# Transformer layer on eight cores: memory keys moved between the projection's heads, attention sums released in two steps, six query chunks on three bank pairs, and loads reordered

### What does this kernel compute?

```python
h = rms_norm(x, norm_mix_g)
dq, dk, dv, fq, fk, fv, f_logit = split(h @ w_in)   # 4 + 4 heads of 128; q and k RMS-normed
o_diff = A1 @ dv - lam * (A2 @ dv)                  # two softmax maps a head, T5 bias, chunk mask
o_fox = softmax(fq fk^T + cum(log f)[t] - cum(log f)[s]) @ fv
x = x + concat(rms_norm(o_diff), rms_norm(o_fox)) @ w_out
q = rms_norm(rms_norm(x) @ w_cq)                    # 4 heads of 256
k, v = split(rms_norm(mem) @ w_ckv)                 # "memory keys" (normed) and "memory values"
x = x + softmax(q k^T / 16) v @ w_co
# mixture of experts: the best of 4 groups, the best 2 of its 4 experts, each a gated MLP of width 512
x = x + sum over 2 experts: gate * ((silu(t @ w_gate) * (t @ w_up)) @ w_down)
```

### What was edited?

Seven edits.

1. In the projection, the memory keys of heads 0 and 1 come after block 11, those of heads 2 and 3 after block 13, and the memory values after blocks 14 and 15, where all four stood behind block 15. The third quarter of the memory weights goes into the attention's buffer `eta`, the fourth into third 1 once memory keys 0 and 1 are done. Eight conversions are issued after blocks 0, 1, 2, 3, 5, 6, 9 and 13, where they stood after 7 to 14.
2. The attention sums are released in two steps: the three query tiles in banks 4 and 5 first, the fourth (bank 6) after its own copy. The multiplication of the reciprocals by lambda becomes part of the addition of the two maps.
3. The last six query chunks use bank pairs 0, 2 and 4 in turn where all used 2 and 4, and in that stretch the ones-matmul of a chunk (qB) comes after the next chunk's projection (qA), the square (a step qS) after the rsqrt of the chunk before.
4. At the start, the gain of the first norm is loaded before the second row block, the first value weights before the forget weights, the parameters after the first row's norm on ScalarE, and the gain of the memory norm and the routing constants later.
5. At the experts' start the queue issues gu 0, dn 0, gu 1, the four gathers, dn 1, and then gu and dn of 2 and 3, where it issued gu 0 to 3, the gathers, dn 0 to 3.
6. The routing's 0/1 table `A1` moves to `bta`, since dn 0 now lands earlier where it lay.
7. The first half of `w_out` is loaded after memory keys 2 and 3, the second after block 15.

```diff
@@ -140,15 +140,25 @@
              ("cols", 1, 0), ("gate", 0), ("cols", 1, 1)]
-    chunks = [("A", f, tg) for f in range(16) for tg in range(4)] + [("mA", h) for h in range(4)]
+    def head(f):
+        return [("A", f, tg) for tg in range(4)]
+    def memory(k):
+        return [("mA", 2 * k), ("mA", 2 * k + 1)]
+    def values(k):
+        return [("mV", k, 0), ("mV", k, 1)]
+    chunks = sum([head(f) for f in range(12)], []) + memory(0) + head(12) + head(13) + memory(1) + head(14) + values(0) + head(15) + values(1)
     after = {2: [("gate", 1)], 4: [("biasT",)], 8: [("split",)], 12: [("turnk", 0)], 14: [("turnk", 1)], 16: [("turnq", 0)], 18: [("turnq", 1)]}
+    last = None
     for n, st in enumerate(chunks):
         walk.append(st)
-        if n >= 1:
-            walk.append(("B", chunks[n - 1]))
+        if last:
+            walk.append(("B", last))
+        last = st if st[0] != "mV" else None
         walk += after.get(n, [])
-    walk.append(("B", chunks[-1]))
-    return walk + [("mV", half, mt) for half in range(2) for mt in range(2)]
+    return walk
@@ -186,7 +196,8 @@
             walk.append(("res", n, 0))
-        if 0 <= n - 7 < 16:
+        late = n >= NT
+        if 0 <= n - 7 < 16 and not late:
             walk.append(("qB",) + divmod(n - 7, 4))
@@ -194,6 +205,9 @@
             walk.append(("qA",) + divmod(n - 6, 4))
+            if late:
+                walk.append(("qB",) + divmod(n - 7, 4))
+            walk.append(("qS",) + divmod(n - 6, 4))
         if n % 2 == 1 and n // 2 < 48 - sum(CONVERTS):
@@ -355,7 +369,7 @@
     V1 = h2flat[:, 12288:12288 + 3072].rearrange("p (i a) -> p i a", a=2 * NTILE)
-    A1 = mflat[:, 10752:12288].rearrange("p (i a) -> p i a", a=NTILE)
+    A1 = bta[:, 0:1536].rearrange("p (i a) -> p i a", a=NTILE)
@@ -465,6 +480,11 @@
+    def cq_bank(u):
+        return 2 + 2 * (u % 2) if u < NT - 6 else 2 * ((u - (NT - 6)) % 3)
@@ -517,13 +537,9 @@
         load_rows(0, 0)
+        load_gain(0)
         load_rows(0, 1)
-        load_gain(0)
-        load_rows(0, 2)
-        load_rows(0, 3)
-        load_gain(1)
-        e.dma_start(out=rcst[:], in_=rcst_d[:, :]).then_inc(got_rcst.at(by=16), 16)
-        for t in range(4, 10):
+        for t in range(2, 10):
             load_rows(0, t)
@@ -535,8 +551,10 @@
                         in_=bt_d[127:127 + 128 * 1535].rearrange("(p r) -> p r", r=1535)[:, 384 * h:384 * h + 256]).then_inc(got_bias.at(h, by=16), 16)
+        load_gain(1)
         load_rows(1, 0)
         load_rows(1, 1)
+        e.dma_start(out=rcst[:], in_=rcst_d[:, :]).then_inc(got_rcst.at(by=16), 16)
@@ -580,9 +598,9 @@
         e.dma_start(out=half[:], in_=half_d[:, :]).then_inc(got_half.at(by=16), 16)
+        e.dma_start(out=wv[0], in_=wvp_d[0]).then_inc(got_wv[0].at(by=16), 16)
         e.dma_start(out=wfb[:], in_=wf_d[:, :]).then_inc(got_wf.at(by=16), 16)
-        for i in range(2):
-            e.dma_start(out=wv[i], in_=wvp_d[i]).then_inc(got_wv[i].at(by=16), 16)
+        e.dma_start(out=wv[1], in_=wvp_d[1]).then_inc(got_wv[1].at(by=16), 16)
         e.memset(vaug[:, :, :, 128:130], 1.0).then_inc(v_one.at(), 1)
@@ -598,25 +616,29 @@
         e.memset(augq.rearrange("p t (h r) -> p t h r", r=32)[:, :, :, 0:3], 1.0).then_inc(aug_zero.at("q"), 1)
-        for f in range(12, 16):
-            load_f(f)
         done = 0
-        for f in range(7, 16):
+        for f in range(16):
             po.wait_ge(proj_mm, proj_mm.no("A", f, 3))
-            if f == 7:
+            if f < 4:
+                load_f(f + 12)
+            elif f == 4:
+                po.wait_ge(aug_turned, aug_turned.all())
+                e.dma_start(out=eta[:], in_=w_ckv_d[2]).then_inc(got_ckv2.at(by=16), 16)
+            elif f == 7:
                 load_third(1, w_ckv_d[0], ("ckv", 0))
             elif f == 11:
                 load_third(2, w_ckv_d[1], ("ckv", 1))
-            elif f == 15:
-                load_third(0, w_ckv_d[2], ("ckv", 2))
-            if f < 15:
+                po.wait_ge(proj_mm, proj_mm.no("mA", 1))
+                load_third(1, w_ckv_d[3], ("ckv", 3))
+            if f in (0, 1, 2, 3, 5, 6, 9, 13):
                 convert(done)
                 done += 1
-        po.wait_ge(proj_mm, proj_mm.no("mA", 1))
-        load_third(1, w_ckv_d[3], ("ckv", 3))
+            if f == 13:
+                po.wait_ge(proj_mm, proj_mm.no("mA", 3))
+                load_third(2, w_out_d[0], ("out", 0))
+        load_third(0, w_out_d[1], ("out", 1))
         po.wait_ge(proj_mm, proj_mm.all())
-        load_third(2, w_out_d[0], ("out", 0))
-        load_third(0, w_out_d[1], ("out", 1))
         for h in range(2):
@@ -676,13 +698,16 @@
         po.wait_ge(route_v, route_v.no("idxw"))
-        for i in range(NSLOT):
-            load_gu(i)
+        load_gu(0)
+        load_dn(0)
+        load_gu(1)
         po.wait_ge(route_v, route_v.all())
         po.wait_ge(rows_zeroed, rows_zeroed.all())
         for i in range(NH):
             gather(i)
-        for i in range(NSLOT):
+        load_dn(1)
+        for i in range(2, NSLOT):
+            load_gu(i)
             load_dn(i)
@@ -809,10 +834,12 @@
                 _, hf, mt = st
-                third = hf
-                pe.wait_ge(got_third[third], got_third[third].no("ckv", 2 + hf))
+                if hf == 0:
+                    pe.wait_ge(got_ckv2, got_ckv2.all())
+                else:
+                    pe.wait_ge(got_third[1], got_third[1].no("ckv", 3))
                 bank = wait_bank(st)
-                wsl = wring[third].rearrange("p (c n) -> p c n", n=512)
+                wsl = (eta[:] if hf == 0 else wring[1]).rearrange("p (c n) -> p c n", n=512)
                 for c in range(8):
@@ -860,12 +887,12 @@
                 g = group_no[p, I]
-                if j == 0 and g >= 1:
-                    pe.wait_ge(acc_out, acc_out.no(*groups[g - 1]))
                 et = ET[s_use["S", p, n] % 4].rearrange("p (c q) -> p c q", q=512)
                 for t in range(i0 - 4 * I, 4):
                     i = 4 * I + t
+                    if j == 0 and g >= 1 and t in (0, 3):
+                        pe.wait_ge(acc_out, acc_out.no(*groups[g - 1], t))
                     for c in range(2):
@@ -906,12 +933,16 @@
                 pe.wait_ge(col_stored, col_stored.no(2, 4 * tg + 3))
-                if u >= 2:
+                if u >= NT - 6:
+                    pe.wait_ge(res_added, res_added.no(0, NT - 1, 1))
+                if u > NT - 6:
+                    pe.wait_ge(cq_out, cq_out.no(*cq_back[u - 3]))
+                elif 2 <= u < NT - 6:
                     pe.wait_ge(cq_out, cq_out.no(*cq_back[u - 2]))
                 wsl = wcq[h].rearrange("p (c n) -> p c n", n=256)
                 for b in range(2):
                     for c in range(8):
-                        i = e.matmul(ps[2 + 2 * (u % 2) + b], lhsT=wsl[:, c, b * 128:(b + 1) * 128], rhs=hT2[:, c, tg * 512:(tg + 1) * 512],
+                        i = e.matmul(ps[cq_bank(u) + b], lhsT=wsl[:, c, b * 128:(b + 1) * 128], rhs=hT2[:, c, tg * 512:(tg + 1) * 512],
                                      start=(c == 0), stop=(c == 7))
@@ -1047,13 +1078,13 @@
+        flf = fl[:].rearrange("p t h -> p (t h)")
+        first = [(st[1], st[2]) for st in start if st[0] == "row"]
+        rows(*first[0])
         e.dma_start(out=par[:], in_=par_d[:, :]).then_inc(got_par.at(by=16), 16)
         e.dma_start(out=line[:], in_=line_d[:, :]).then_inc(got_full.at(0, by=16), 16)
         e.dma_start(out=full[:], in_=full_d[:, :]).then_inc(got_full.at(1, by=16), 16)
-        flf = fl[:].rearrange("p t h -> p (t h)")
-        first = [(st[1], st[2]) for st in start if st[0] == "row"]
-        for stage, t in first[:2]:
-            rows(stage, t)
+        rows(*first[1])
         ahead = first[2:]
@@ -1118,13 +1149,13 @@
                 rows(2, st[1])
-            elif st[0] == "qA":
+            elif st[0] == "qS":
                 _, tg, h = st
-                u = cq_use[st]
+                u = cq_use["qA", tg, h]
                 ac.wait_ge(cq_mm, cq_mm.no(tg, h))
                 if u >= 1:
                     ac.wait_ge(cq_ss, cq_ss.no(*cq_back[u - 1]))
-                e.activation(out=sqa[:].rearrange("p (b n) -> p b n", n=512), in_=pair(2 + 2 * (u % 2)), func=AF.Square).then_inc(cq_sq.at(tg, h), 1)
+                e.activation(out=sqa[:].rearrange("p (b n) -> p b n", n=512), in_=pair(cq_bank(u)), func=AF.Square).then_inc(cq_sq.at(tg, h), 1)
             elif st[0] == "qB":
@@ -1308,16 +1339,13 @@
                 after("r")
+                e.tensor_tensor(out=o4[:, :, 0:3, :], in0=accAB[:, :, :, 0:128], in1=r4[:, :, 0:3].unsqueeze(3).broadcast_to([128, 2, 3, 128]),
+                                op=ALU.mult).then_inc(acc_out.at(p, I, 0), 1)
+                e.tensor_tensor(out=o4[:, :, 3, :], in0=accC[:, :, 0:128], in1=r4[:, :, 3].unsqueeze(2).broadcast_to([128, 2, 128]),
+                                op=ALU.mult).then_inc(acc_out.at(p, I, 3), 1)
```

(14 more changed lines are left out.)

### What does the profiler show before the change?

One profiled execution on the slowest core, in us unless ns is written; L12 is line 12 of the kernel. 1 busy time (PEld: TensorE's weight loads), 2 busy tenths in 40 slices (PEclk: granted clock), 3 DMA queues, 4 the chain that ended last, 5 costly groups with the idle time before them and its releaser, 6 DMA issues.

```text
span 1370.7 us, 20384 instructions; the slowest of 8 cores (1327.9 to 1370.7 us)
## 1 busy us (share of the span) xinstructions
PE 1036.6 (76%) x7133; PEld 543.8 (40%) x7133; DVE 530.1 (39%) x889; ACT 604.4 (44%) x968; POOL 244.6 (18%) x282
## 2 busy tenths in 40 slices
PE   2999999278897787787998789815878888888400
PEld 1454444134455555554443235412434444444100
DVE  1444433133524434434654247760212222222255
ACT  2466888236565675673444564302323332332100
POOL 1011000000000000000000000133555555554100
PEclk9899999689999998999999999957999999999855
DMA  9681179979959999999857501148595846645399
GB/s 205 141 184 16 17 93 119 116 132 123 144 102 154 121 126 130 121 114 136 96 72 90 81 1 62 63 143 276 188 316 192 294 138 193 220 134 187 103 328 330
DMA packets 51714, 198.74 MB, mean 145 GB/s; under 512 B 16892, under 2 KB 17692, under 8 KB 39840
## 3 DMA queue, kind: packets, MB, share of 16 engines
q0 software_dynamic: 35728, 146.09, 56.3%
q1 hardware_dynamic: 13248, 42.50, 10.5%
q10 hardware_dynamic: 2640, 8.85, 1.6%
HBM read 332.92 MB, written 88.34 MB: 307 GB/s over the span
## 4 chain that ended last, share of the span: by engine, by line
PE 62%; DMA 12%; DVE 10%; issue 7%; ACT 4%; another core or an unknown queue 4%; SPq 0%; POOL 0%; DVEq 0%; ACTq 0%; POOLq 0%
PE ps L1003 9%; PE ps L893 8%; PE ps L781 8%; PE ps L870 7%; PE ps L1027 5%; DMA mixT<-yrows 5%; PE ps L754 4%; PE ps L914 4%; PE ps L841 3%; DMA wrall<-w_ckv 3%; PE ps L846 3%; DMA et<-hrows,idxt 2%; DMA big<-wvp 2%; DVE sq L1333 2%
## 5 line engine op out<-in xcount | busy, mean ns | idle before, releaser
L1106 ACT ACTIVATE et<-ps 128x1024 bf16<-128x1024 f32 x240 | 210.2, 896 | 155.4 <-PE ps L855 55.9
L870 PE MATMUL ps<-big,et 128*128 128x129 bf16 x1632 | 141.1, 229 | 38.7 <-DVE aux L1316 38.6
L870 PEld LDWEIGHTS ps<-big,et 128*128 128x128 bf16 x1632 | 105.7, 102 | 73.9 <-issue 72.5
L781 PE MATMUL ps<-mixT,wrall 128*128 128x512 bf16 x512 | 122.2, 382 | 1.5 <-DVE big L1284 1.5
L893 PE MATMUL ps<-wrall,mixT 128*128 128x512 bf16 x512 | 119.6, 386 | 3.9 <-DVE mixT L1372 3.0
L1167 ACT ACTIVATE rs<-ps 128x1024 bf16<-128x1024 bf16 x47 | 48.1, 1023 | 150.5 <-PE ps L988 107.8
L1044 ACT ACTIVATE et<-big 128x1024 bf16<-128x1024 f32 x50 | 52.7, 1054 | 96.4 <-DVE big L1348 83.4
L1284 DVE SCALAR_TENSOR_TENSOR big<-ps,par_sb,rs 128x512 bf16<-128x512 f32 x64 | 48.0, 751 | 80.1 <-ACT rs L1094 80.0
L781 PEld LDWEIGHTS ps<-mixT,wrall 128*128 128x128 bf16 x512 | 50.2, 99 | 62.0 <-issue 4.0
L893 PEld LDWEIGHTS ps<-wrall,mixT 128*128 128x128 bf16 x512 | 49.5, 99 | 63.0 <-issue 8.8
L1512 DVE COPY bt<-ps 128x512 bf16<-128x512 bf16 x47 | 20.0, 425 | 136.2 <-PE ps L1011 89.5
(11 more groups left out here) (221 smaller groups left out, 1750.6 us busy)
## 6 DMA issues: line engine op xcount, KB each, us to landing
wgu<-w_exp POOLq DMA_DIRECT2D x32, 1024.0 KB, 16.1
big<-x SPq DMA_DIRECT2D x32, 512.0 KB, 16.0
wdn<-w_exp POOLq DMA_DIRECT2D x16, 1024.0 KB, 15.8
mixT<-yrows SPq DMA_DIRECT2D x32, 512.0 KB, 14.0
out<-big ACTq DMA_DIRECT2D x16, 512.0 KB, 8.5
wrall<-wqk POOLq DMA_DIRECT2D x16, 256.0 KB, 10.4
wrall<-w_ckv POOLq DMA_DIRECT2D x4, 1024.0 KB, 32.4
hrows<-aux SPq DMA_DIRECT2D x16, 256.0 KB, 2.0
```

The costliest lines, as they stand in the source:

```text
L781: i = e.matmul(bank, lhsT=wsl[:, c, :], rhs=hT[:, c, tg * 512:(tg + 1) * 512], start=(c == 0), stop=(c == 7))
L870: m = e.matmul(acc(c, t), lhsT=et[:, c, (i - i0) * 128:(i - i0 + 1) * 128], rhs=vaug[:, j, PAIRS[p][c], 0:129], start=(j == 0 and (t == 0 ...
L1106: e.activation(out=et[:, :, 0:ncol], in_=psS[k % 2][:, :, 0:ncol], func=AF.Exp).then_inc(exp_done.at(p, n), 1)
```

### How long did it take before?

| | before |
|---|---|
| median of 3 runs | 1370.96 us (1370.76 to 1375.13) |
| the profiled execution | 1371.73 us |
| its span on the slowest core (core 1) | 1370.7 us |
| spans of the 8 cores | 1327.9 to 1370.7 us |
| TensorE (PE) busy | 1036.6 us, 76% |
| ScalarE (ACT) busy | 604.4 us, 44% |
| VectorE (DVE) busy | 530.1 us, 39% |
| granted TensorE clock, mean of the slowest core | 0.905 |

### Did it help?

Run time went down by 3.3%.

The changed kernel took 1322.6 and 1322.8 us, against 1370.76 to 1375.13 us before: ratio 0.9667, 95% interval 0.9618 to 0.9716.

The account below looks back on a forecast made before the run. The kernel was taken as bound by TensorE and its waits, stage after stage. Gains of 32 + 9 + 8 + 8 + 3 = 60 us give 1311, set to 1314 us for possible losses, range 1299 to 1332.

Parts of the forecast that it names:

- a lower clock or waits in the expert stage: Whole kernel: part of the 60 us may be given back this way, so 1314 us was said instead of 1311.
- TensorE no longer stands for the memory weights at the end of the projection: End of the projection: the 30.4 us wait goes, and with it some slow matmuls, 32 us gained.
- The reason given in the forecast: End of the projection: last two loads queue behind conversions issued simultaneously; earlier, DMA engines were little more than half busy (0.57).
- Slow matmuls after the idle stretch: End of the projection: some slow matmuls after TensorE's wait go with it, counted within the 32 us.
- The start, 3 us: Kernel start: value weights, taking 28.92 us, land some 3 us earlier with a gain and constants out of their way.
- Attention, 9 us: Attention: 38.6 us of waits at 23 group changes shrink by a copy and a small operation; 9 us gained.
- a wait ahead of the fourth query tile: Attention: some of the gain from the earlier release comes back as this wait, leaving 9 us.
- Late query chunks, 8 us: Late query chunks: pitch falls from 5.42 to 3.9 us, six times 1.5 less a longer tail, 8 us.
- The experts' start, 8 us: Experts' start: gathers waiting 15.66 us behind about 8 MB of weights land some 10 us earlier; 8 us gained.
- The condition named with it: Experts' start: dn 1, gu 2 and gu 3 must follow the gathers in time for the 8 us.

### Why the prediction had the direction and cause right, and the size too large

It forecast 1314 us (1299 to 1332) from a gain of 60 us less a discount for a lower clock or waits in the expert stage; the changed kernel took 1322.7, some 48 us less than before, and the mean core gained 52.7 us to its last expert matmul.

**The main cause: TensorE no longer stands for the memory weights at the end of the projection.** It stood 28 to 31 us for them on every core before the change, and none waits now. Attention starts 32.8 us earlier on average (290.8 to 258.0), as forecast (32 us, plus 3 for the start). With only the projection's part changed the gain stays in the total: 1331 to 1341 us against 1358 to 1375. Two things remove the wait, and either alone does most of it. With only the eight conversions issued earlier the kernel took 1335.2 us against 1364.1, and attention started at 263.0. With these conversions put back late and the rest as changed, the new order of steps and the spare buffer among it, attention started at 264.9. The reason given in the forecast, loads stuck behind conversions while the engines had been half busy, was right and understated: the DMA engines of core 3 were busy 0.11 of the time from 105 to 175 us and 0.95 from 175 to 235.

```profile
105.00:175.00 70.00, 68.51 (x364) 34.05 (x363) 29.63 (x50) 52.06 (x93) 4.30 (x6) 1.00 0.11 16
175.00:235.00 60.00, 60.00 (x280) 27.20 (x279) 23.23 (x31) 53.03 (x93) 5.24 (x10) 1.00 0.95 120
```

These are the stretches of core 3 before the change (busy us of PE, PEld, DVE, ACT, POOL, then the granted clock, DMA share, GB/s).

**Slow matmuls after the idle stretch: right.** From 235 to 275 us, where TensorE had stood for 28 us on core 3 before the change, the granted clock of that core was 0.68 on average, a mix of the 1.2 and 2.4 GHz levels; after the change it was 1.00, 2.4 GHz throughout. The first sixteen memory-value matmuls after the stop took 5.50 us before the change (core 1), and sixteen matmuls of that shape take 3.45 us without it.

**The start, 3 us: too large.** Values are done 0.7 us earlier on average (106.7 to 106.0). The first value weights took 27.8 us to come instead of 28.9.

**Attention, 9 us: too small, and partly for another reason.** The waits for emptied sums fell by 12.3 us, from 38.6 to 26.3. The two pieces taken out of them come to 13 us: 23 times the 0.415 us copy and 15 times the multiplication by lambda, which measured 0.229 us where the forecast took 0.195. The forecast took 3 off for a wait ahead of the fourth query tile that doesn't show. The stage became 15.1 us shorter; with the one-step release put back it was 15.9 us longer. The rest goes with the clock: for the same matmuls TensorE was busy 270.0 us at a granted clock of 0.96, against 277.7 us at 0.93 with the one-step release, and some of that is lost again in other waits. The forecast counted on the clock only as a loss.

**Late query chunks, 8 us: right, but the stage gained nothing.** The pitch went from 5.42 to 3.89 us, forecast 3.9. Freed of the other effect the stage went from 140.6 to 132.4 us. In the changed kernel it took 141.0, since every core now waits 3.7 to 8.2 us, 6.3 on average, for the last rows of x, a wait that none had before, and TensorE is busy 2 us longer there, at a granted clock of 0.96 instead of 0.98. This is the first step missing in the sum: attention paces the conversions, so a faster attention fills the DMA engines at its end. Rows of x then took 30.4 us to land instead of 15.4 with the slower attention. With two conversions moved behind the output projection they took 12.9 us, the wait was zero on all cores and the kernel took 1301.7 to 1311.4 us. The Trainium skill says in "DMA: Bandwidth & Descriptors", section "Issuing engines are not separate DMA queues", that transfers issued by different engines run on the same 16 DMA engines and interleave. The trace agrees: the rows are issued by SyncE and the conversions by GpSimd, and the rows slow down with the conversions from 12.9 to 30.4 us.

**The experts' start, 8 us: right on average, and the step that failed on the core that sets the time.** The first tile starts 9.2 us earlier, and the mean core keeps 7.3 us of it to its last expert matmul, or 5.1 us against the kernel with only this order put back. The condition named with it, that the weights put behind the gathers must still come in time, was not met everywhere. With the order put back, the fifth tile comes 7 to 10 us later on five cores, but on cores 2, 3 and 6 between 1 us later and 2 us earlier, and core 3 is the slowest. There the rows of the fifth tile took 21.3 us to land behind these weights, against 13.1 on core 0. With the old order put back the kernel took 1315.1 to 1325.2 us, no longer than the changed one, though runs that spread by 10 us can't settle a difference of 8. The time is that of one core, and a gain that this core doesn't have is no gain.

**Between cross-attention and routing 2.2 us were lost, a term that the sum didn't have.** It is the clock: TensorE's waits there are the same, and its granted clock fell from 0.955 to 0.938 on the mean core while its busy time rose from 106.7 to 109.0 us. What lowered it isn't shown. On core 3, before and after:

```profile
771.40:887.50 116.10, 106.15 (x670) 50.97 (x671) 69.30 (x80) 59.38 (x112) 0.91 (x2) 0.96 0.10 37
```

```profile
727.00:846.90 119.90, 110.12 (x671) 52.02 (x672) 69.28 (x80) 59.46 (x112) 0.94 (x2) 0.93 0.18 49
```

So on the mean core, of 60 us forecast, the start lacks 2.3, the query stage 8, the stage before the routing 2.2 and the experts 0.7, while attention brought 6.1 more: 52.9, against 52.7 measured. That the sum came this close is partly luck, since attention's surplus, about half of it from a clock that nobody forecast, made up for nearly half of what was missing. The slowest core gained 4 us less than the mean. It was core 1 before, with its last expert matmul at 1284.1 us, and is core 3 now, at 1235.6. Core 1 itself gained 64.3 us and core 3 only 32.8, as its expert tiles took 346.4 us instead of 331.5. The forecast was read from one core's trace and had no term for this.

### What carries over to other kernels?

When an engine waits for a load, look first at what was issued ahead of it and whether the DMA engines were idle a stage earlier: here the time at which transfers that nobody needed yet were issued was worth 28 us by itself, with no change to the load. When background transfers are paced by a stage, speeding up the stage compresses them; check what needs the same engines at its end. Follow an earlier start down to the unit after the prefetched ones, and on the core that sets the time, before counting it.

### What did the runs show of the hardware?

Conversions from float32 to bfloat16 fill the DMA engines at a low count of bytes: on core 3 before the change the engines were 0.95 busy at 120 GB/s from 175 to 235 us. In the expert stage of the same core in the changed kernel, with weights read as bfloat16, slices with a share of 9 tenths or more move 218 to 430 GB/s, half of them 300 to 355. Slices of 2.1 us from 875 us on (share in tenths, GB/s):

```profile
DMA  8999855999989999999997999997983072306046
GB/s 278 332 251 409 345 135 129 274 305 320 308 297 312 347 347 308 301 312 359 401 218 191 430 418 393 418 355 205 368 332 120 8 249 80 62 19 247 0 107 251
```

Part of the difference is in what is counted. Attention issues 30 conversions, which would be 63 MB by their float32 side and are 31 MB by their bfloat16 side (1024 KB each), and in the 330 us of it 128 GB/s, or 42 MB, moved in all. So the count takes the bytes written, and twice as many are read; 120 GB/s of conversions would be some 240 GB/s read, an estimate from these numbers. Engines can thus be full at less than half of the GB/s that the profile shows elsewhere, and the digits, not the GB/s, tell whether there is room.
